# S5 outputs from Toeplitz strips: 32-row products for four positions at once, with VectorE copying the strips to their channels

### What does this kernel compute?

```python
bu = jnp.einsum('blgh,gph->blgp', xf, b_bar)          # x into the state
_, hs = lax.associative_scan(_ssm_combine, (a_full, bu), axis=1)
y = jnp.einsum('blgp,ghp->blgh', hs, c_mat).real + d_skip * xf
z = jax.nn.gelu(y)
out = z * jax.nn.sigmoid(z @ w_glu + b_glu)           # the GLU
```

### What was edited?

`KTx` becomes `KTs`: per block one strip with 96 zeros, the lag-0 block and lags 1 to 7, 32 channels wide. A 128-column window of it is the matrix from one input position to four output positions, so a product takes 32 rows (one group) and gives four positions by 32 channels on the 128 partitions of the group's own bank. The tables `W` are laid out so that one 128-column matrix with a step of eight elements covers four positions. ScalarE writes GELU into a buffer by position (`z_by_pos`), and VectorE copies each 32-partition strip to its channels in `bA`. The kernel row's evacuation takes one operation on ScalarE and one on VectorE. Only block 0 is issued ahead of the wait for the states. The first GLU column tile of four output blocks waits for each input block alone.

```diff
-KTx = aux_b.rearrange("p (s t m) -> p s t m", s=4, t=8)
+KTs = aux_b[:, 0:1408].rearrange("p (s c) -> p s c", s=4)
+z_by_pos = hb[:, 1024:15360].rearrange("p (s q n) -> p s q n", s=7, q=4)
...
-            return (t[:, 0:2304].rearrange("p (t q r m) -> p t q r m", t=9, q=4, r=2),
+            return (t[:, 0:2304].rearrange("p (t m q r) -> p t q r m", t=9, q=4, r=2),
...
-        def within(l, k, b):
-            for tau in range(2 * b + 2):
-                lo = max(tau, 2 * b)
-                n = 2 * b + 2 - lo
-                h.matmul(bank[:, 256 * (lo - 2 * b):512]..., lhsT=KTx[:, k % 4, tau, :], rhs=place(k, lo - tau, n), ...)
+        def within(l, k):
+            zb = [banks.take(e, act_done, ("z", l, k, q)) for q in range(4)]
+            for B in range(2):
+                for j in range(4 * B + 4):
+                    lag = 32 * (3 + 4 * B - j)
+                    for q in range(4):
+                        p = slice(32 * q, 32 * q + 32)
+                        h.matmul(zb[q][:, 256 * B:256 * B + 256]..., lhsT=KTs[p, k % 4, lag:lag + 128],
+                                 rhs=place(k, j, 1)[p, 0, :, :], ..., tile_position=(32 * q, 0))
...
-                    for i2 in range(2):
-                        for ri in range(2):
-                            for q in range(4):
-                                ins = h.matmul(yb[k, b][p, 256 * i2:256 * i2 + 256], lhsT=W[:, 2 * b + i2 + 1, q, ri, :],
-                                               rhs=Hst[:, 4 * k + q, ri, ...], ..., tile_position=(0, 32 * q))
+                for q in range(4):
+                    for B in range(2):
+                        for ri in range(2):
+                            ins = h.matmul(zb[q][:, 256 * B:256 * B + 256], lhsT=Wc[:, 2 * q + ri, 32 * (4 * B + 1):32 * (4 * B + 5)],
+                                           rhs=Hst[:, 4 * k + q, ri, ...], ...)
...
+                if half == 0 and ti == 0:
+                    bs = [banks.take(e, act_done, ("GLU", l, m, 0)) for m in range(4)]
+                    for k in range(8):
+                        e.wait_ge(dve_done, dve_done.at(("zc", l, k)))
+                        for m in range(4):
+                            ins = h.matmul(bs[m][:, 0:tn], lhsT=wts[:, s, k, 128 * m:128 * m + 128], rhs=bufk(bA, k, t0, tn), ...)
...
 # ScalarE
-            for q in range(4):
-                done(h.activation(out=KTx[p, k % 4, 1:8, 32 * q:32 * q + 32], in_=kt_bank[l, k][p, 32:256]..., func=AF.Copy), ("kt", l, k))
+            done(h.activation(out=KTs[:, k % 4, 128:352], in_=kt_bank[l, k][:, 32:256], func=AF.Copy), ("kt", l, k))
...
-                    done(h.activation(out=place(k, 2 * b, 2), in_=pst_of["z", l, k, b][:]..., func=AF.Gelu_apprx_tanh), ("z", l, k, b))
+                    done(h.activation(out=z_by_pos[:, k % 7, q, :], in_=pst_of["z", l, k, q][:, :], func=AF.Gelu_apprx_tanh), ("z", l, k, q))
...
 # VectorE
-            for q in range(4):
-                done(h.scalar_tensor_tensor(out=KTx[p, k % 4, 0, 32 * q:32 * q + 32], in0=ident[p, 32 * q:32 * q + 32], ...), ("ktd", l, k))
+            done(h.scalar_tensor_tensor(out=KTs[:, k % 4, 96:128], in0=ident32[:], ...), ("ktd", l, k))
+
+        def to_channels(l, k):
+            for q in range(4):
+                for i in range(4):
+                    e.wait_ge(act_done, act_done.at(("z", l, k, q)))
+                    done(h.tensor_copy(out=place(k, 0, 8)[32 * q:32 * q + 32, i::4, :, :],
+                                       in_=z_by_pos[32 * i:32 * i + 32, k % 7, q, :].rearrange("p (i b c) -> p i b c", i=2, b=16)), ("zc", l, k))
...
             advance(chain, 1000)
-            for k in range(2, 8):
-                kernel_diag(l, k)
+            to_channels(l, 0)
+            for k in range(1, 8):
+                if k < 7:
+                    kernel_diag(l, k + 1)
+                to_channels(l, k)
             glu_stage(l)
```

More of the change, by code:

```diff
@@ L147, in build_once @@
     bsp = din("bsp", [DEPTH, 1, 512])
-    ident_d = din("ident", [128, 128])
+    ident_d = din("ident", [128, 32])
     tmask_d = din("tmask", [128, 128])
@@ L184, in build_once @@
     tb = sb("tb", [128, 4, 512], BF16)
-    ident = sb("ident", [128, 128], F32)
+    ident32 = sb("ident32", [128, 32], F32)
     tmask = sb("tmask", [128, 128], BF16)
@@ L539, in tc_view @@
             t = wts[:, s, :, :].rearrange("p k n -> p (k n)")
-            return (t[:, 0:2304].rearrange("p (t q r m) -> p t q r m", t=9, q=4, r=2),
-                    t[:, 2304:2560].rearrange("p (q r m) -> p q r m", q=4, r=2))
+            return (t[:, 0:2304].rearrange("p (t m q r) -> p t q r m", t=9, q=4, r=2),
+                    t[:, 2304:2560].rearrange("p (m q r) -> p q r m", q=4, r=2))
         def kernel_of(l, k):
@@ L555, in kernel_of @@
             return s
-        def within(l, k, b):
-            bank = banks.take(e, act_done, ("z", l, k, b))
+        def within(l, k):
+            zb = [banks.take(e, act_done, ("z", l, k, q)) for q in range(4)]
             e.wait_ge(act_done, act_done.at(("kt", l, k)))
             e.wait_ge(dve_done, dve_done.at(("ktd", l, k)))
-            for tau in range(2 * b + 2):
-                lo = max(tau, 2 * b)
-                n = 2 * b + 2 - lo
-                h.matmul(bank[:, 256 * (lo - 2 * b):512].rearrange("p (i b c) -> p i b c", i=n, b=16), lhsT=KTx[:, k % 4, tau, :],
-                         rhs=place(k, lo - tau, n), start=(tau == 0), stop=(tau == 0), skip_group_check=(tau > 0))
-            return bank
+            for B in range(2):
[3 more added lines that the diff above has]
+                        p = slice(32 * q, 32 * q + 32)
+                        first = B == 0 and j == 0
+                        h.matmul(zb[q][:, 256 * B:256 * B + 256].rearrange("p (b c) -> p b c", b=16), lhsT=KTs[p, k % 4, lag:lag + 128],
+                                 rhs=place(k, j, 1)[p, 0, :, :], start=first, stop=first, skip_group_check=not first, tile_position=(32 * q, 0))
+            return zb
         def s5_out(l, s0):
@@ L573, in s5_out @@
             s_next = kernel_of(l, 1)
-            yb = {(0, b): within(l, 0, b) for b in (3, 2, 1, 0)}
-            for b in (3, 2):
-                yb[1, b] = within(l, 1, b)
             for k in range(8):
                 W, _ = tc_view(s)
[L579 to L582, removed]
-                    for i2 in range(2):
-                        for ri in range(2):
-                            for q in range(4):
-                                p = slice(32 * q, 32 * q + 32)
-                                ins = h.matmul(yb[k, b][p, 256 * i2:256 * i2 + 256], lhsT=W[:, 2 * b + i2 + 1, q, ri, :],
[L588 to L593, removed]
+                Wc = wts[:, s, :, :].rearrange("p k n -> p (k n)")[:, 0:2304].rearrange("p (n c) -> p c n", c=8)
+                zb = within(l, k)
+                if 0 < k < 7:
+                    s_next = kernel_of(l, k + 1)
+                e.wait_ge(act_done, act_done.at(("state", l, 31)))
+                for q in range(4):
+                    for B in range(2):
+                        for ri in range(2):
+                            ins = h.matmul(zb[q][:, 256 * B:256 * B + 256], lhsT=Wc[:, 2 * q + ri, 32 * (4 * B + 1):32 * (4 * B + 5)],
+                                           rhs=Hst[:, 4 * k + q, ri, :, :, :].rearrange("p a i w -> p a w i"),
+                                           start=False, stop=False, skip_group_check=True)
+                    ins.then_inc(mm_done.sem, mm_done.one(("y", l, k, q)))
                 ys = kt_bank[l, k + 1] if k < 7 else banks.take(e, act_done, ("zs", l, 7))
@@ L597, in s5_out @@
                     e.wait_ge(dve_done, dve_done.at(("ktd", l, k + 1)))
-                h.matmul(ys[:, 256:272], lhsT=KTx[:, k % 4, 0, :], rhs=bA[:, k * NT + 2048:k * NT + 2064], start=(k == 7), stop=(k == 7),
-                         skip_group_check=(k < 7))
                 e.wait_ge(h0b_ld, h0b_ld.at(l))
+                for q in range(4):
+                    p = slice(32 * q, 32 * q + 32)
+                    h.matmul(ys[p, 256:272], lhsT=KTs[p, k % 4, 96:128], rhs=bA[p, k * NT + 2048:k * NT + 2064], start=(k == 7), stop=(k == 7),
+                             skip_group_check=(k < 7), tile_position=(32 * q, 32 * q))
                 for ri in range(2):
@@ L612, in glu_half @@
                 t0, tn = TT[ti]
+                if half == 0 and ti == 0:
[3 more added lines that the diff above has]
+                        for m in range(4):
+                            ins = h.matmul(bs[m][:, 0:tn], lhsT=wts[:, s, k, 128 * m:128 * m + 128], rhs=bufk(bA, k, t0, tn),
+                                           start=(k == 0), stop=(k == 7))
+                            if k == 7:
+                                ins.then_inc(mm_done.sem, mm_done.one(("GLU", l, m, 0)))
+                    continue
+                if ti == 4:
+                    e.wait_ge(act_done, act_done.at(("zs", l, 7)))
```

(43 more changed lines are left out.)

### Where does the old version spend its time?

The page is one execution under the profiler, slowest core; times in us unless marked ns, Lnnn a source line. Parts: engine busy times, 40 slices in busy tenths (PEclk is TensorE's granted clock), DMA queues, the critical chain, the costliest instruction groups (busy, mean ns, idle before and its releaser), DMA issues.

```text
span 2053.2 us, 38289 instructions; the slowest of 8 cores (2039.0 to 2053.2 us)
## 1 busy us (share of the span) xinstructions
PE 1926.4 (94%) x13577; PEld 1063.7 (52%) x13608; DVE 1233.3 (60%) x2671; ACT 922.7 (45%) x1871; POOL 156.0 (8%) x203
## 2 busy tenths in 40 slices
PE   1687999999999999999999899998999999999997
PEld 0244445554555555555555544554555555555554
DVE  6877888962664475576462588885366324343457
ACT  3865743454466334334066584445437530302113
POOL 1001101001000111011000100100000000000000
PEclk9889999999999999999999999999999999999998
DMA  9734544317541566776446321201753142222114
GB/s 182 165 102 95 66 60 57 63 56 145 91 112 27 84 107 120 124 134 112 74 144 163 55 43 22 42 26 59 153 123 82 21 63 42 42 41 37 27 21 166
DMA packets 156459, 171.87 MB, mean 84 GB/s; under 512 B 7728, under 2 KB 151216, under 8 KB 156144
## 3 DMA queue, kind: packets, MB, share of 16 engines
q0 software_dynamic: 91728, 99.40, 31.9%
q1 hardware_dynamic: 33184, 51.76, 7.9%
q10 hardware_dynamic: 31360, 18.26, 3.4%
HBM read 225.32 MB, written 32.96 MB: 126 GB/s over the span
## 4 chain that ended last, share of the span: by engine, by line
PE 75%; DVE 13%; issue 6%; ACT 3%; DMA 3%; DVEq 0%; POOL 0%; ACTq 0%; POOLq 0%; SPq 0%
PE ps L346 55%; PE ps L347 8%; DVE sb_arena L1267 8%; PE ps L494 3%; PE ps L565 3%; PE ps L587 2%; PE ps L474 2%; DVE sb_bB L1267 1%; DMA sb_wts<-w_ada 1%; PE ps L368 1%; DMA sb_wts<-w_in 1%; PE ps L357 1%; ACT sb_hb L1004 1%; DVE sb_bB L1502 1%; ACT sb_arena L669 0%
## 5 line engine op out<-in xcount | busy, mean ns | idle before, releaser
L346 PE MATMUL ps<-sb_hb,sb_wts 128*128 128x416 bf16 (+2 forms) x4461 | 902.0, 342 | 30.2 <-DVE sb_bA L1360 13.8
L346 PEld LDWEIGHTS ps<-sb_hb,sb_wts 128*128 128x128 bf16 x4480 | 432.2, 99 | 382.0 <-issue 50.3
L1334 DVE SCALAR_TENSOR_TENSOR sb_x<-ps,sb_mod,sb_x 128x416 f32<-128x416 f32 (+1 forms) x400 | 248.2, 642 | 161.4 <-PE ps L347 160.6
L346 PE MATMUL ps<-sb_bA,sb_wts 128*128 128x416 bf16 (+1 forms) x1680 | 332.3, 338 | 1.3 <-ACT sb_bA L1155 1.3
L346 PE MATMUL ps<-sb_bB,sb_wts 128*128 128x416 bf16 (+1 forms) x1680 | 332.3, 338 | 0.9 <-DVE sb_x L1334 0.9
L1039 ACT ACTIVATE sb_tb<-ps 128x416 bf16<-128x416 f32 (+1 forms) x320 | 157.1, 514 | 340.4 <-PE ps L347 320.7
L346 PEld LDWEIGHTS ps<-sb_bB,sb_wts 128*128 128x128 bf16 x1680 | 164.2, 98 | 129.6 <-issue 1.2
L346 PEld LDWEIGHTS ps<-sb_bA,sb_wts 128*128 128x128 bf16 x1680 | 163.8, 98 | 129.1 <-issue 1.5
L347 PE MATMUL ps<-sb_hb,sb_wts 128*128 128x416 bf16 (+3 forms) x640 | 218.1, 341 | 0.1
L1004 ACT ACTIVATE sb_hb<-sb_x 128x416 bf16<-128x416 f32 (+1 forms) x200 | 95.5, 535 | 173.4 <-DVE sb_x L1334 153.1
L1267 DVE TENSOR_TENSOR sb_arena<-sb_arena,sb_s5c 128x1024 f32<-128x1024 f32 (+2 forms) x152 | 150.3, 997 | 14.7 <-DVE sb_arena L1267 0.5
(11 more groups left out here) (158 smaller groups left out, 1740.8 us busy)
## 6 DMA issues: line engine op xcount, KB each, us to landing
sb_wts<-w_ff POOLq DMA_DIRECT2D x64, 512.0 KB, 8.5
sb_wts<-w_ada POOLq DMA_DIRECT2D x48, 512.0 KB, 10.2
sb_wts<-w_in POOLq DMA_DIRECT2D x40, 512.0 KB, 10.1
sb_x<-xT SPq DMA_DIRECT2D x8, 1664.0 KB, 18.8
sb_wts<-tctab POOLq DMA_DIRECT2D x16, 640.0 KB, 4.2
xs<-sb_x SPq DMA_DIRECT2D x4, 1664.0 KB, 6.2
sb_x<-xs SPq DMA_DIRECT2D x4, 1664.0 KB, 18.9
yT<-sb_x SPq DMA_DIRECT2D x4, 1664.0 KB, 6.2
```

What stands on the lines that cost most here:

```text
L346: h.matmul(bank[:, 0:tn], lhsT=wts[:, s, k, 128 * mm:128 * mm + 128], rhs=bufk(src, k, t0, tn), start=(k == 0), stop=False)
L1334: done(h.scalar_tensor_tensor(out=x[:, m, 0:hc], in0=p[:, 0:hc], scalar=mod[:, gate + m, 0:1], in1=x[:, m, 0:hc], op0=ALU.mult, op1=ALU.ad ...
```

### How long did it take before?

| what | value |
|---|---|
| median of 3 runs | 2055.62 us (2055.32 to 2055.7) |
| the profiled execution | 2054.78 us, span 2053.2 us |
| busy TensorE (PE) | 1926.4 us, 94% of the span |
| busy VectorE (DVE) | 1233.3 us, 60% |
| busy ScalarE (ACT) | 922.7 us, 45% |
| PE busy in 456 to 486 us (S5 outputs of layer 0) | 30.0 of 30 us |
| DVE busy in the same stretch | 3.9 us |
| ACT busy in the same stretch | 16.5 us |
| granted TensorE clock there | 1.00 |

### Faster or slower?

Slower: a run takes 3.7% more time than it did.

The changed kernel took 2132.4 us (median of 4 runs, 2129.48 to 2134.92) against 2055.47 us before: ratio 1.0374, 95% interval 1.0361 to 1.0387, so 77 us slower. Its profiled execution has a span of 2132.6 us on the slowest core.

A forecast was written before the change was run, and what follows sets the result against it. TensorE sets the S5 stage's pace before the change, VectorE with its copies after it. Eight blocks of 5.4 us and an earlier start save 10.5 to 11.5 us a layer, 22 in all: 2034 us, range 2014 to 2056.

The forecast's parts named there:

- the sum of the costs: S5 stage of both layers: TensorE's cheaper products against VectorE's added copies, 22 us gained in all, to 2034 us.
- VectorE's copies: S5 stage: 16 added 32x512 bf16 copies per block at 320 ns each, a block costing VectorE 5.4 us.
- The products inside a run: S5 stage: 768 products of 32 rows replace the 128-row within-chunk products, 31 ns each, about 24 us.
- The state products: S5 stage: 1,024 state-output products, 40.1 us, become 256 of full width at 132 ns, about 34 us.
- TensorE's work per block of 128 channels: S5 stage: falls from about 7 to 4.3 us per channel block, samples included.
- The slower side that the prediction named: S5 stage: copies take 417 ns or more, a block 6.9 us, time 2058 us or more; chance of slower 0.14.
- late weights: End of the S5 stage: GLU tiles about a microsecond later because their weights have less time to land.
- The sum for the stage: S5 stage: earlier scan end and eight 5.4 us blocks bring the four GLU tiles 10.5 to 11.5 us earlier per layer.

### Why was the prediction wrong in its direction?

The prediction was 2034 us (range 2014 to 2056), a gain of 22 us; the change lost 77 us.

**The main cause.** The step that failed is the sum of the costs: it held TensorE's products and VectorE's copies, and nothing for the engine that writes the state-output tables, whose new layout it treated as free. ScalarE writes them for both layers (line L669 before, L678 after), and with the new layout successive bf16 elements lie 16 bytes apart: an operation of 512 elements takes 2.72 us instead of 0.71 us. That adds about 132 us of ScalarE time (68.7 us in the 40 operations for layer 0, 63.4 us in the 80 for layer 1, sums of the groups by form). With the layout alone put into the kernel before, the time was 2166.27 us against 2053.26. With the writes in runs of neighbours again and all else as changed (so that TensorE finds the entries in the wrong places), it was 2029.25 us. So the writes cost 103 us of the changed kernel's time of 2132.4 us.

**What the writes held up.** The prediction gives no reason for leaving them out. In the page before, ScalarE is busy 45% of the span, and its table writes stand at almost nothing in the chain of waits (`ACT sb_arena L669 0%`). But at the start of the kernel and in layer 0's FFN they hold the buffers in which VectorE makes the next table entries, and they share ScalarE's order with the copies that free TensorE's banks. There the slower writes became the path: they are over 8% of the chain of the changed kernel (4.2%, 3.5% and, for the first eight, about 1%). The share of the page's critical chain says what an operation costs now, not what it may cost at four times its length.

**The products inside a run, now of 32 rows.** Predicted 31 ns each and about 24 us in both layers, from the 32-row products that were already there. Measured 25.8 us for 768. Right.

**The state products, fewer and of full width.** Predicted 34 us for 256. Measured 35.7 us. Right in size. Their weight loads took 147 ns with the step, and 101 ns where they read neighbouring columns.

**TensorE's work per block of 128 channels, predicted at 4.3 us.** Measured 4.9 us from one block to the next where TensorE waited for nothing (507.55 to 512.46 us). The records are 1.49 us for the products inside a run, 2.12 us for the state products, 0.49 us for the samples and 1.13 us for the eight kernel-row products, and overlap a little. The last took 0.40 us before; their moving operand is now read with a step of 16 bytes. This term was undersized by 0.6 us. It hardly counted, as VectorE's copies set the pace: with the writes in runs, reading neighbouring elements as well changed the time from 2029.25 to 2027.32 us, which the intervals do not tell from zero.

**VectorE's copies, predicted at 320 ns and 5.4 us a block.** Measured 293 ns for one; 16 in a row took 5.02 to 5.4 us with the gaps between them, and a block 5.2 to 5.6 us where VectorE waited for nothing. Right, but the 320 ns left no room of its own for the gaps: the guess for one copy was a little high, and the gaps made up for it. The estimate from the Trainium skill's page "VectorE: DVE Perf Modes", perf-mode tier table, was 0.29 us, and the trace agrees for one copy (293 ns). It comes out with half the slope of VectorE's two-input bf16 rows (158 ns for 16 elements, 417 ns for 512), which the prediction does not say. The slower side that the prediction named, copies of 417 ns or more, did not come about.

**VectorE and the weights at the end of the stage.** The timeline of the changed kernel at the end of layer 0's S5 stage (start, us, engine, line, what; POOL issues the weight loads) shows both:

```profile
529.21 1.51 POOL L1732 DMA_DIRECT2D sb_wts<-w_glu  x2 [4.38 <-PE ps L602]
...
533.57 10.73 DVE L1561 COPY sb_bA<-sb_hb 32x512 bf16<-32x512 bf16 x32
...
541.17 8.65 PE L616 MATMUL ps<-sb_bA,sb_wts 128*128 128x416 bf16 x32 [3.14 <-DMA sb_wts<-w_glu]
```

The GLU's first weights land 12 us after their issue, 3.1 us after TensorE had nothing else to do. The granted clock in 540 to 550 us, after that gap, is 0.66 of full, a mix of its two levels of 1.2 and 2.4 GHz; the 32 products take 8.65 us where four tiles took 5.64 us before. The prediction had one microsecond for late weights and nothing for the clock. In layer 0 it had the tiles 10.5 to 11.5 us earlier than before; the stage gained 6.9.

**The sum for the stage, predicted at 10.5 to 11.5 us a layer.** The two stages gave 6.9 and 12.7 us in the changed kernel. With the tables written in runs they gave 10.9 and 11.4 us by the traces, and the whole kernel gained 24 us. So the predicted 22 us was right for the part of the change that the prediction looked at, in part by luck: in that run, in layer 0, the weights still came 1.65 us late and the 32 products took 7.47 us, while the copies ended 1.3 us earlier than summed, counted from the first kernel row.

### What carries over to other kernels?

When a change moves the layout of a table, list every instruction that writes or reads it, and price each with its new step, also those far from where the change acts and off the present critical chain. When a consumer needs a scattered layout, look at the order in which the producer runs through the elements: the same addresses in another order took 2045.87 us instead of 2132.4. A share of busy time well below one does not make an engine's work free, when it serves an in-order queue that others wait on.

### What did the runs show of the hardware?

- ScalarE, one operation with 512 bf16 outputs from fp32: 0.71 us with neighbouring elements in runs of 16, 1.15 to 1.17 us with successive writes 4 bytes apart in fours (and a strided input), 2.72 to 2.80 us with successive writes 16 bytes apart. The Trainium skill's page "ScalarE: Activation LUTs", section "What ACT_TABLE_LOAD costs", gives about 280 ns plus 0.833 ns per element for an operation with one operand read per partition, as here the scale: 0.707 us by estimate. The trace agrees for runs (706 to 708 ns) and not for the 16-byte step, where the measurement decides.
- The Trainium skill's page "SBUF — State Buffer", in the note on SBUF cachelines of its section on Door 1 (the DMA port swizzle), says that accesses which change their 16-byte line each time pay a penalty, and in the same note that a step of 8 bf16 is free. The runs agree with the first (one write to each 16 bytes: 2.72 us, four: 1.15 us) and not with the second, the 2.72 us being for a step of 8 bf16; the measurement decides.
- TensorE, in the changed kernel: a product with a moving operand of 256 bf16 columns read with a 16-byte step took 646 ns, against 271 ns in the kernel before; a 128-column weight load with that step 147 ns, against 101 ns for the same loads of neighbouring columns.
